# Key swaps moved around the third value unit, and a convolution's mean and variance moved into attention, on eight cores

## The chip, the cores and the metric

The kernel runs on all 8 cores of one Trainium2 chip. Every core runs the same program on its own tables and its own 128 of the 1,024 query rows. The metric is the device time in microseconds of the slowest core; lower is better.

## The reference, cut to what matters

Two transformer blocks run one after the other. The first one (an mLSTM, a windowed and a stick-breaking attention) is untouched. The second one has two branches on the same normed rows: a convolution branch and a sparse attention. The change lies between the projections and the end of this attention.

```python
def conformer_conv_branch(u, ln_g, ln_b, dw_w, dw_b, pw_out):
    a, gate = jnp.split(u, 2, axis=-1)
    h = a * jax.nn.sigmoid(gate)
    h = causal_depthwise_conv(h, dw_w, dw_b)      # 31 taps, 1024 channels
    h = layer_norm(h, ln_g, ln_b)                 # mean and variance over the channels
    h = jax.nn.silu(h)
    return h @ pw_out

# sparse attention, 8 heads, 2 key heads, 16 meta tokens, 1024 + 16 keys
q = rope(q); k = rope(k)                          # q_idx, k_idx choose 256 keys per row
logits = q @ k.T * HEAD_DIM ** -0.5 ; p = softmax(where(chosen, logits, -inf))
o = p @ v ; y_b = o @ attn_w_o

stream = stream + (g_a * y_a + g_b * y_b) @ w_merge_out
```

## The kernel before, in words

Each engine has one instruction stream written out by hand (`@block.sync`, `@block.tensor`, `@block.gpsimd`, `@block.scalar`, `@block.vector`), and semaphores tie them. An engine does its instructions in the order of the program text, so a wait holds back everything behind it on that engine. There is no planner.

**PSUM units.** The eight PSUM banks are used as four units of two banks. The list `order` (L1399) gives every product of TensorE a name, and its place in the list gives its unit, `(n + 3) % 4`. `begin(name)` makes TensorE wait until the unit's former tenant was released, `filled(engine, name)` makes an engine wait for the product, and `emptied(engine, name)` waits for its release.

**Keys, values and queries.** After the index scores are there, VectorE searches the threshold of the top 256 keys. Beside it TensorE makes the projections: `UG`, `UA` (the convolution's input), the keys `K00` to `K11` (two heads, two halves of 520 tokens), the values `V0` and `V1` (four tiles of 128 tokens each) and `V2` (only the 16 meta tokens; L1807 to L1814). Then come the key swaps `SK00` to `SK11` (L1815 to L1818), products with a permutation that exchange the halves of each head, as the rotary embedding needs. For each key half VectorE multiplies the raw keys by the cosines (L2240), the swapped ones by the sines (L2243) and adds (L2246). Its first step of this kind stands right behind the search; the second one needs `SK00`.

**Convolution.** GpSimd convolves channel tiles 0 to 2 and gates the second half of the input. VectorE convolves tiles 3 to 5 after the rotation of the keys, then rotates the queries, then convolves tiles 6 and 7 (`convolve`, L2221 to L2234). TensorE meanwhile projects the queries `Q0`, `Q1` and the gates `GA0` to `GB1`.

**Between convolution and attention.** The layer norm's mean comes from `CS` (`sum_rows` at L1832, the products at L1736): 16 matmul records against a matrix of ones. VectorE scales it (`c_mean`, L2276) and subtracts it from all 8 tiles (L2280), ScalarE squares (L2012), TensorE sums the squares (`CV`), ScalarE takes the root (L2014), VectorE the reciprocal (L2287) and multiplies (L2291). `LM`, the logits of the meta tokens, lies between `CS` and `CV` on TensorE (L1838, L1840).

**Attention.** Nine units of work `u` (8 heads and the two halo rows, `NU` = 9) run as a pipeline of three steps on TensorE: scores `L{u}` (L1855; L1853 for the halo unit), nine transposes of the probabilities of unit u-2 (L1862, L1864) and the product with the values for unit u-3 (L1879, L1882). VectorE makes the logits (L2299, L2300), their maximum (L2304), and for the unit before the reciprocal and the scaling (L2309, L2311). ScalarE takes the exponential (L2018), copies the transposes of unit u-2 out of PSUM (L2025, L2026) and the result of unit u-3 (L2035). In ScalarE's stream the exponential of unit u stands ahead of the copy of unit u-2.

**After attention.** TensorE makes `WO0`, `WO1` (the output projection), then `PW0`, `PW1` on the normed and activated convolution (eight Silu on ScalarE, L2038), the merge, and the feed-forward.

**Weights.** SyncE loads each weight chunk into a ring of three slots once the product three chunks back is made (`chunk_last`); the chunk for `GA0` waits for `V2`.

## Time and profile before

| what | us |
|---|---|
| three timed executions | 1187.41, 1204.01, 1313.03 (median 1204.01) |
| the profiled execution, its own time | 1187.05 |
| its span, core 5, the slowest of 8 | 1185.1 |
| spans of the other cores | 1174.4 to 1183.0 |
| granted TensorE clock, mean of a core | 0.954 to 0.961 |
| TensorE matmul busy | 1069.6 (90%) |
| VectorE busy | 649.5 (55%) |
| ScalarE busy | 406.2 (34%) |
| GpSimd busy | 223.9 (19%) |

The profile covers one execution on the slowest core. Its own time is 1.95 us above its span; the difference lies outside the first and the last instruction. Busy shares are means over all stages and say little of one stage. Times of a row are counted from the first instruction of the span.

### The profile page before, as it was taken

What the parts mean: (1) busy time and instruction counts of PE and PEld (TensorE: products, weight loads), DVE (VectorE), ACT (ScalarE), POOL (GpSimd) and SP (SyncE); (2) the same over time, 40 slices, a digit from 0 to 9 for tenths busy, and PEclk for the clock granted to TensorE, in tenths of its full rate; (3) what the DMA queues carried; (4) which work ended last, traced back from release to release, by engine and by line L of the source; (5) the groups of instructions that cost most, each with busy time, mean ns of one, the idle gap of its engine ahead of it and who ended that gap; (6) DMA issues with size and microseconds to landing.
All of it is one profiled execution on the core that took longest, in us unless ns stands there. A gap on an engine that the chain in (4) does not pass through costs nothing.

```text
span 1185.1 us, 17248 instructions; the slowest of 8 cores (1174.4 to 1185.1 us)
## 1 busy us (share of the span) xinstructions
PE 1069.6 (90%) x6947; PEld 933.0 (79%) x6947; DVE 649.5 (55%) x1213; ACT 406.2 (34%) x762; POOL 223.9 (19%) x346
## 2 busy tenths in 40 slices
PE   2799999999999789987899979999995799989987
PEld 2278999789997778776678877698895669979987
DVE  1854222364614699978655642899699550125521
ACT  3243232425416688887332231300000332011101
POOL 1000000000005499400330000068870000000000
PEclk9999999999999899999699988999998798989999
DMA  9734232232311000000640084160075001748754
GB/s 261 255 143 178 71 108 67 95 106 82 107 55 41 1 1 1 1 1 1 192 131 1 1 251 179 41 244 1 18 267 213 1 1 43 271 184 292 269 198 147
DMA packets 23070, 133.95 MB, mean 113 GB/s; under 512 B 3952, under 2 KB 4800, under 8 KB 17104
## 3 DMA queue, kind: packets, MB, share of 16 engines
q1 hardware_dynamic: 22480, 132.32, 32.3%
q8 instruction: 55, 0.90, 0.3%
q10 hardware_dynamic: 288, 0.54, 0.2%
q0 software_dynamic: 224, 0.01, 0.2%
q14 instruction: 23, 0.19, 0.1%
HBM read 131.80 MB, written 0.52 MB: 112 GB/s over the span
## 4 chain that ended last, share of the span: by engine, by line
PE 34%; DVE 13%; POOL 1%; ACT 1%; issue 1%; DMA 1%; POOLq 0%; DVEq 0%; ACTq 0%
PE ps L1703 12%; PE ps L1531 7%; DVE relu_dots L2161 3%; PE ps L1906 3%; PE ps L1812 3%; PE ps L1882 2%; DVE conv_T L2232 2%; DVE conv_sums L2232 2%; PE ps L1720 2%; PE ps L1786 1%; PE ps L1736 1%; POOL w_out_low L117 1%; DMA w_out<-in_w_out 1%; PE ps L1855 1%; PE ps L1864 1%
## 5 line engine op out<-in xcount | busy, mean ns | idle before, releaser
L549 DVE TENSOR_TENSOR w_in_low<-w_in_ring,w_in_high 128x1024 fp32r<-128x1024 f32 (+2 forms) x52 | 61.3, 1186 | 155.5 <-ACT w_in_high L438 155.1
L359 PE MATMUL ps<-w_in_high,h_split 128*128 128x256 f32 x672 | 146.1, 285 | 0.0
L359 PEld LDWEIGHTS ps<-w_in_high,h_split 128*128 128x128 f32 x672 | 114.3, 194 | 0.1
L1703 PE MATMUL ps<-own_h_T,weight_ring 128*128 128x130 f32 (+1 forms) x704 | 91.2, 294 | 5.5 <-DVE own_h_T L2080 4.2
L1703 PEld LDWEIGHTS ps<-own_h_T,weight_ring 128*128 128x128 f32 x704 | 90.0, 199 | 6.8 <-DVE own_h_T L2080 4.5
L1703 PE MATMUL ps<-h_T,weight_ring 128*128 128x130 f32 x704 | 80.6, 278 | 3.7 <-DVE h_T L2339 3.7
L364 PE MATMUL ps<-h_split,w_in_high 128*128 128x512 f32 (+2 forms) x288 | 82.3, 393 | 1.6 <-DVE h_split L542 1.6
L1703 PEld LDWEIGHTS ps<-h_T,weight_ring 128*128 128x128 f32 x704 | 80.4, 193 | 4.0 <-DVE h_T L2339 4.0
L438 ACT CAST w_in_high<-w_in_ring 128x1024 fp32r<-128x1024 f32 (+2 forms) x52 | 52.8, 1018 | 85.0 <-DMA w_in_ring<-in_w_in 84.9
L364 PEld LDWEIGHTS ps<-h_split,w_in_high 128*128 128x128 f32 (+2 forms) x288 | 52.1, 181 | 16.1 <-issue 1.8
L359 PE MATMUL ps<-w_in_low,h_split 128*128 128x256 f32 x224 | 64.0, 286 | 0.0
L359 PE MATMUL ps<-w_in_high,h_high_first 128*128 128x256 f32 x224 | 63.8, 285 | 0.0
L359 PE MATMUL ps<-w_in_low,h_high_first 128*128 128x256 f32 x224 | 63.4, 283 | 0.0
L1940 POOL TENSOR_TENSOR conv_T<-conv_T,conv_term 128x130 f32<-128x130 f32 x90 | 48.4, 538 | 7.5
L1254 DVE TENSOR_TENSOR_SCAN stick_a<-masks,stick_b 128x128 f32<-128x128 f32 (+7 forms) x32 | 47.7, 1490 | 1.1
L1906 PE MATMUL ps<-feed_forward_T,weight_ring 128*128 128x128 f32 x352 | 41.0, 281 | 5.0 <-DVE feed_forward_T L2344 5.0
L1906 PEld LDWEIGHTS ps<-feed_forward_T,weight_ring 128*128 128x128 f32 x352 | 40.8, 198 | 5.1 <-DVE feed_forward_T L2344 5.1
L359 PEld LDWEIGHTS ps<-w_in_low,h_split 128*128 128x128 f32 x224 | 43.7, 195 | 0.0
L359 PEld LDWEIGHTS ps<-w_in_low,h_high_first 128*128 128x128 f32 x224 | 43.0, 192 | 0.2 <-issue 0.2
L359 PEld LDWEIGHTS ps<-w_in_high,h_high_first 128*128 128x128 f32 x224 | 43.0, 192 | 0.2 <-issue 0.2
L533 POOL MEMSET minus_head_rows<- 128x512 bf16 x1 | 0.5, 529 | 224.9 <-DVE cu_T L559 224.9
L1937 POOL TENSOR_SCALAR conv_term<-gated_u,channel_columns 128x130 f32<-128x130 f32 x90 | 41.1, 457 | 8.8
(428 smaller groups left out, 2363.8 us busy)
## 6 DMA issues: line engine op xcount, KB each, us to landing
weight_ring<-in_win SPq DMA_DIRECT2D x12, 2048.0 KB, 8.2
w_in_ring<-in_w_in SPq DMA_DIRECT2D x44, 512.0 KB, 4.5
weight_ring<-in_up SPq DMA_DIRECT2D x11, 2048.0 KB, 8.1
weight_ring<-in_down SPq DMA_DIRECT2D x8, 1408.0 KB, 7.2
w_mod_shift_scale<-in_w_mod SPq DMA_DIRECT2D x3, 2048.0 KB, 24.0
w_mod_gate<-in_w_mod SPq DMA_DIRECT2D x4, 1024.0 KB, 7.9
w_out<-in_w_out SPq DMA_DIRECT2D x2, 2048.0 KB, 14.4
stream<-in_x SPq DMA_DIRECT2D x1, 4096.0 KB, 32.2
```

The source lines that it names most:

```text
L359: mm = nc.tensor.matmul(ps[:, b + i // 2, WIDE * (i % 2):WIDE * (i % 2 + 1)], h[:, k, P * i:P * (i + 1)], w, start=start, stop=stop)
L364: mm = nc.tensor.matmul(ps[0:width, b + g, :], w[:, first:first + width], h[:, k, :], start=start, stop=stop)
L438: nc.scalar.copy(w_tile(w_parts_in[0], v, k0, k1), w_tile(w_ring, v, k0, k1)).then_inc(wi_high, 1)
L549: nc.vector.tensor_tensor(w_tile(w_parts_in[1], v, k0, k1), w_tile(w_ring, v, k0, k1), w_tile(w_parts_in[0], v, k0, k1).bitcast(F32), ALU. ...
L1254: nc.vector.tensor_tensor_scan(e[:, ::-1], ones[:, 0:1].to_broadcast([P, w]), b[:, ::-1], 0.0, ALU.mult, ALU.add).then_inc(st_vec, 1)
L1531: mm = nc.tensor.matmul(ps[:, 2 * (i % 2) + s, :], y[:, k, :], wt[:, k, 512 * s:512 * (s + 1)], start=(k == 0 and n == 0), stop=(k == KT - ...
L1703: mm = nc.tensor.matmul(ps[:, b + j // 2, width * (j % 2):width * (j % 2 + 1)], w[:, k, P * j:P * (j + 1)], x[:, k, first:first + width], ...
L1812: mm = nc.tensor.matmul(ps[0:r, b + i % 4 // 2, 256 * (i % 2):256 * (i % 2 + 1)], hT[:, k, first:first + r], w[:, k, 2 * P:4 * P], start=( ...
L1906: mm = nc.tensor.matmul(ps[:, b, 0:P], w[:, k, :], actT[:, k, :], start=(k == 0), stop=(k == FT - 1))
L1937: nc.gpsimd.tensor_scalar(pool_term[:, :], x_t, w_t, 0.0, ALU.mult, ALU.add).then_inc(pool_step, 1)
L1940: ins = nc.gpsimd.tensor_tensor(y, y, pool_term[:, :], ALU.add)
L2232: step(nc.vector.scalar_tensor_tensor(y, x_t, w_t, y, ALU.mult, ALU.add))
```

## The change

The key swaps of head 0, `SK00` and `SK01`, are issued ahead of `V2`, and those of head 1 behind it; the places in `order` follow. `CS`, `LM` and `CV` leave the list: `LM` and `CS` get the last places of units 2 and 3, `CV` has no unit any more. On TensorE `LM` comes right behind the gates; then `L0` and `L1`; then `CS`, which waits for the convolution; then the rest of attention. The sum of squares (`variance`) is made at loop turn 5, between the transposes of unit 3 and the values' product of unit 2, into free columns of bank 7. ScalarE squares at turn 2, between the exponential of unit 2 and the copy of unit 0, and takes the root behind the whole attention loop. VectorE makes the meta logits and units 0 and 1 first, then the mean, then the scaling of unit 0, then the subtraction, and does the reciprocal and the multiplication with it behind the attention loop. Nothing is computed more or less often than before; the sums are the same.

```diff
@@ -1398,9 +1398,8 @@
...
                  + [f"DOT{h}" for h in range(NI + 1)] + ["HS"] + ["UG0", "HB0", "UA0", "HB1", "UG1", "HB2", "UA1", "HB3"]
-                 + ["K00", "K01", "HB4", "K10", "HB5", "K11", "V0", "V1", "V2",
-                    "SK00", "SK01", "SK10", "SK11", "Q0", "Q1", "GA0", "SQ0", "SQ1", "GA1", "GB0", "GB1", "CS",
-                    "LM", "CV"])
+                 + ["K00", "K01", "HB4", "K10", "HB5", "K11", "V0", "V1", "SK00", "SK01", "V2",
+                    "SK10", "SK11", "Q0", "Q1", "GA0", "SQ0", "SQ1", "GA1", "GB0", "GB1"])
         unit = {}
...
@@ -1409,6 +1408,9 @@
...
             used[(n + 3) % 4] += 1
+        for name, s in (("LM", 2), ("CS", 3)):
+            unit[name] = (s, used[s])
+            used[s] += 1
         before_attention = list(used)
...
@@ -1475,6 +1477,7 @@
...
         NU = NQ + 1
+        VARIANCE_AT, variance, var_full = 5, ps[:, 7, 256:256 + A], sem("var_full")
...
@@ -1804,7 +1807,14 @@
...
                             agree(4 + g)
+                def swap_keys(g):
+                    for half in range(2):
+                        emptied(pe, f"K{g}{half}")
+                        swap(f"SK{g}{half}", swap128, raw[:, g, H * half:H * (half + 1)])
+
                 for n in range(3):
+                    if n == 2:
+                        swap_keys(0)
                     b = begin(f"V{n}")
...
@@ -1812,10 +1822,7 @@
...
                     mm.then_inc(full(f"V{n}"), 1)
-                for g in range(NKV):
-                    for half in range(2):
-                        emptied(pe, f"K{g}{half}")
-                        swap(f"SK{g}{half}", swap128, raw[:, g, H * half:H * (half + 1)])
+                swap_keys(1)
                 for n in range(2):
...
@@ -1827,10 +1834,6 @@
...
                     project(f"GB{n}", 10 + n, hT_own, A0, A)
-                pe.wait_ge(conv_ready, KT - POOL_TILES)
-                pe.wait_ge(pool_conv, POOL_TILES)
-                sum_rows("CS", convT, A)
-
                 pe.wait_ge(keys_ready, NKV + NQ // 4)
...
@@ -1839,10 +1842,6 @@
...
                 mm.then_inc(full("LM"), 1)
-                pe.wait_ge(c_sq_done, 1)
-                sum_rows("CV", c_sq, A)
-                for s in (2, 3):
-                    pe.wait_ge(unit_free[s], before_attention[s])
                 for u in range(NU + 3):
...
@@ -1854,6 +1853,13 @@
...
                         mm.then_inc(full(f"L{u}"), 1)
+                    if u == 1:
+                        pe.wait_ge(conv_ready, KT - POOL_TILES)
+                        pe.wait_ge(pool_conv, POOL_TILES)
+                        sum_rows("CS", convT, A)
+                    if u == 2:
+                        for s in (2, 3):
+                            pe.wait_ge(unit_free[s], before_attention[s])
                     if 2 <= u < NU + 2:
...
@@ -1869,6 +1875,11 @@
...
                             pe.wait_ge(l_out, m)
+                        if u == VARIANCE_AT:
+                            pe.wait_ge(c_sq_done, 1)
+                            for k in range(KT):
+                                mm = nc.tensor.matmul(variance, ones, c_sq[:, k, :], start=(k == 0), stop=(k == KT - 1))
+                            mm.then_inc(var_full, 1)
                         for g in range(NKV) if halo(m) else (m // 4,):
...
@@ -2008,15 +2019,14 @@
...
                 gate(3, "GB1")
-                act.wait_ge(c_mid, 2)
-                nc.scalar.activation(c_sq[:, :, :], convT[:, :, :], ACT.Square).then_inc(c_sq_done, 1)
-                filled(act, "CV")
-                nc.scalar.activation(c_root[:, :], flat("CV", A), ACT.Sqrt, scale=1.0 / D, bias=eps_col).then_inc(free("CV"), 1)
                 for u in range(NU + 3):
...
                                              accum_out=l_sum[:, u % 3:u % 3 + 1]).then_inc(l_exp, 1)
+                    if u == 2:
+                        act.wait_ge(c_mid, 2)
+                        nc.scalar.activation(c_sq[:, :, :], convT[:, :, :], ACT.Square).then_inc(c_sq_done, 1)
                     if 2 <= u < NU + 2:
...
@@ -2033,6 +2043,8 @@
...
                             nc.scalar.copy(attT[:, m, 2:A], ps[:, 7, 0:P]).then_inc(l_out, 1)
+                act.wait_ge(var_full, 1)
+                nc.scalar.activation(c_root[:, :], variance, ACT.Sqrt, scale=1.0 / D, bias=eps_col).then_inc(c_rt, 1)
                 act.wait_ge(c_ln, 2)
...
@@ -2272,24 +2284,11 @@
...
-                filled(dve, "CS")
-                nc.vector.tensor_scalar(c_mean[:, :], flat("CS", A), 1.0 / D, None, ALU.mult).then_inc(c_mid, 1)
-                dve.wait_ge(c_mid, 1)
-                dve.sem_inc(free("CS"), 1)
-                dve.wait_ge(conv_ready, KT - POOL_TILES)
-                nc.vector.tensor_tensor(convT[:, :, :], convT[:, :, :], over_tiles(c_mean[:, :]), ALU.subtract).then_inc(c_mid, 1)
                 filled(dve, "LM")
...
                 dve.sem_inc(free("LM"), 1)
-                emptied(dve, "CV")
-                nc.vector.reciprocal(c_rstd[:, :], c_root[:, :]).then_inc(c_ln, 1)
-                dve.wait_ge(c_ln, 1)
-                dve.wait_ge(c_mid, 2)
-                dve.wait_ge(c_sq_done, 1)
-                nc.vector.tensor_tensor(convT[:, :, :], convT[:, :, :], over_tiles(c_rstd[:, :]), ALU.mult).then_inc(c_ln, 1)
-
                 for u in range(NU + 1):
...
@@ -2302,6 +2301,11 @@
...
                         nc.vector.tensor_reduce(l_max[:, u % 3:u % 3 + 1], p, AX.X, ALU.max, negate=True).then_inc(l_max_s, 1)
+                    if u == 1:
+                        filled(dve, "CS")
+                        nc.vector.tensor_scalar(c_mean[:, :], flat("CS", A), 1.0 / D, None, ALU.mult).then_inc(c_mid, 1)
+                        dve.wait_ge(c_mid, 1)
+                        dve.sem_inc(free("CS"), 1)
                     if u:
...
@@ -2309,7 +2313,16 @@
...
                         nc.vector.tensor_scalar(prob[:, m % 3, :], prob[:, m % 3, :], rec, None, ALU.mult).then_inc(l_prob, 1)
-
+                    if u == 1:
+                        dve.wait_ge(conv_ready, KT - POOL_TILES)
+                        nc.vector.tensor_tensor(convT[:, :, :], convT[:, :, :], over_tiles(c_mean[:, :]), ALU.subtract).then_inc(c_mid, 1)
+
+                dve.wait_ge(c_rt, 1)
+                nc.vector.reciprocal(c_rstd[:, :], c_root[:, :]).then_inc(c_ln, 1)
+                dve.wait_ge(c_ln, 1)
+                dve.wait_ge(c_mid, 2)
+                dve.wait_ge(c_sq_done, 1)
+                nc.vector.tensor_tensor(convT[:, :, :], convT[:, :, :], over_tiles(c_rstd[:, :]), ALU.mult).then_inc(c_ln, 1)
...
```

## Rows read from the trace of the kernel before

**Rows 1.** The chain that ended last: start us, us, engine, tile, line.

```profile
825.09 31.18 PE ps L1812 x144
...
924.69 1.08 ACT conv_squares L2012
...
940.15 1.25 ACT probs L2018 x2
941.55 0.91 ACT probs_T L2026
```

**Rows 2.** Timeline of PEld and PE: start, us, operation [idle before it <-releaser].

```profile
852.64 3.13 PEld L1812 LDWEIGHTS ps<-weight_ring,all_h_T 128*16 128x16 f32 x16 [0.33 <-issue]
...
856.20 3.77 PE L1728 MATMUL ps<-raw_heads,masks 128*128 128x260 f32 x16
```

**Rows 3.** Timeline of DVE, the rotation of the keys, first and last swapped half.

```profile
857.38 0.70 DVE L2243 TENSOR_TENSOR swapped_heads<-ps,rope_tables 128x520 f32<-128x520 f32 x1 [8.90 <-PE ps L1728]
...
864.37 0.69 DVE L2243 TENSOR_TENSOR swapped_heads<-ps,rope_tables 128x520 f32<-128x520 f32 x1
```

**Rows 4.** Timelines of DVE (starts of tiles 3, 4, 5, of the queries) and POOL (its last).

```profile
866.06 0.35 DVE L2227 TENSOR_SCALAR conv_T<-gated_u,channel_columns 128x130 f32<-128x130 f32 x1 [0.15 <-DVE keys_rotated L2246]
...
878.12 0.34 DVE L2227 TENSOR_SCALAR conv_T<-gated_u,channel_columns 128x130 f32<-128x130 f32 x1
...
888.84 0.34 DVE L2227 TENSOR_SCALAR conv_T<-gated_u,channel_columns 128x130 f32<-128x130 f32 x1
...
897.29 0.69 DVE L2255 TENSOR_TENSOR q_rotated<-q_raw,own_rope_tables 128x520 f32<-128x520 f32 x1
...
885.60 0.46 POOL L1940 TENSOR_TENSOR conv_T<-conv_T,conv_term 128x130 f32<-128x130 f32 x1
```

**Rows 5.** Busy time by stretch: us, five engines' busy time, clock, DMA share, GB/s.

```profile
866.00:878.00 12.00, 12.00 (x110) 12.00 (x109) 11.91 (x32) 1.19 (x2) 10.10 (x22) 1.00 0.72 251
```

**Rows 6.** Timeline of PE between convolution and attention.

```profile
919.10 3.83 PE L1736 MATMUL ps<-conv_T,masks 128*128 128x130 f32 x16 [12.97 <-DVE conv_T L2234]
922.73 2.09 PE L1838 MATMUL ps<-keys_rotated,q_rotated 128*128 128x16 f32 x16
```

**Rows 7.** Timeline of DVE between convolution and attention's third unit.

```profile
923.41 1.24 DVE L2280 TENSOR_TENSOR conv_T<-conv_T,conv_mean 128x1040 f32<-128x1040 f32 x1
...
929.36 0.97 DVE L2287 RECIPROCAL conv_rstd<-conv_root 128x130 f32<-128x130 f32 x1 [3.68 <-ACT conv_root L2014]
...
931.72 0.17 DVE L2299 COPY probs<-meta_logits 128x16 f32<-128x16 f32 x1
...
936.68 0.15 DVE L2309 RECIPROCAL small<-small 128x1 f32<-128x1 f32 x1
...
937.55 0.17 DVE L2299 COPY probs<-meta_logits 128x16 f32<-128x16 f32 x1
```

**Rows 8.** Timeline of PE in attention: values' product and scores, twice each.

```profile
944.39 3.78 PE L1882 MATMUL ps<-probs_T,values 128*128 128x128 f32 x16
947.96 3.16 PE L1855 MATMUL ps<-keys_rotated,q_rotated 128*128 128x512 f32 x4
...
952.44 2.05 PE L1882 MATMUL ps<-probs_T,values 128*128 128x128 f32 x16
954.33 1.88 PE L1855 MATMUL ps<-keys_rotated,q_rotated 128*128 128x512 f32 x4
```

**Rows 9.** Busy time by stretch, columns as in rows 5.

```profile
943.00:952.00 9.00, 9.00 (x38) 6.58 (x36) 2.14 (x5) 2.57 (x5) 0.00 (x0) 0.62 0.00 0
952.00:970.00 18.00, 18.00 (x113) 13.32 (x113) 12.59 (x19) 8.17 (x16) 0.00 (x0) 1.00 0.00 1
```

**Rows 10.** Timelines of ACT and PE behind attention.

```profile
992.51 1.28 ACT L2038 ACT_TABLE_LOAD   x1
993.81 3.20 ACT L2038 ACTIVATE conv_T<-conv_T,channel_columns 128x130 f32<-128x130 f32 x8
...
1009.74 14.48 PE L1703 MATMUL ps<-conv_T,weight_ring 128*128 128x130 f32 x128
```

## The prediction, made before the change was run

> **What bounds the kernel now.** I read the chain that ended last first, in order of time, because busy shares (TensorE 90%) are means over stages with different limits. Then I read each engine's timeline of the touched stretch, about 850 to 1010 us, and last the granted clock there. Four stages follow each other, each with another engine at its end.
>
> Stage one: the chain runs through the values' products [rows 1] into the key swaps [rows 2], and VectorE has stood still for 8.90 us for the first swap [rows 3]. So TensorE's order sets when VectorE starts again. Stage two: from 857.38 to 919.10 VectorE alone is the limit (key rotation, three tiles, queries, two tiles). TensorE has its gates ready early and then waits 12.97 us for the last tile [rows 6]; its projections are off the path here. Stage three: the norm of the convolution hands over between engines, mean, subtraction, squares, variance, root, reciprocal, and nothing of attention runs beside it. VectorE takes up attention's first unit at 931.72 [rows 7]. Stage four: once the first transposed probabilities are copied (ending at 941.55 + 0.91 = 942.46 [rows 1]), TensorE is the limit: from 943 to 970 it is busy for the whole 27 us, while VectorE has 14.7 and ScalarE 10.7 [rows 9].
>
> **Part 1, the swaps.** `V2` is small: its weight loads begin at 852.64 and the swaps at 856.20 [rows 2], so the swaps of head 0 can start 3.56 us earlier, and VectorE at 857.38 - 3.56 = 853.8. TensorE's total work is the same, and its projections have 13 us of slack later. Is the second head late? One half costs VectorE (864.37 - 857.38) / 3 = 2.33 us [rows 3], so it wants `SK10` at 853.8 + 4.7 = 858.5. TensorE: 852.64, two swaps of 3.77 / 4 = 0.94 each, `V2` 3.56, so `SK10` starts at 858.1, and VectorE can read it 1.18 us after the start (as 856.20 to 857.38), at 859.3. That is a new wait of 0.8 us; `SK11` is there in time. The rotation ends 3.56 - 0.8 = 2.8 us earlier.
>
> Not all of it reaches the end. While GpSimd convolves, a tile takes VectorE 878.12 - 866.06 = 12.06 us; later, with GpSimd done (last instruction 885.60), it takes 897.29 - 888.84 = 8.45 [rows 4]. GpSimd's end hardly moves, since its own work is as before. So the 2.8 us gained lie under it and do only 8.45 / 12.06 = 0.70 of the work: 1.9 to 2.0 us, less a little for GpSimd slowed somewhat longer. I take **1.9 us**; bounds 0 and 2.8. In the shared stretch VectorE is busy for 11.91 of 12 us and GpSimd for 10.10 [rows 5], so they slow each other and do not take full turns.
>
> The Trainium skill (SBUF — State Buffer, "Who interferes with whom") says the reverse of a mild slowdown: a VectorE instruction with two SBUF inputs contends with a GpSimd one that reads SBUF, and whichever comes second blocks fully. By that rule taken strictly an earlier start under GpSimd is worth nothing, and the sum would be 1.9 us smaller; by the rows it is 0.70. The rows decide the sum, and the rule is a rival below.
>
> Queues: `V2` now ends 1.9 us later, and SyncE's load of `GA0`'s weights waits for it. `Q0` and `Q1` (14 us of products) lie between, so nothing waits. `GB1` needs the unit that VectorE frees in the query rotation, which comes earlier too. Cost nothing.
>
> **Part 2, what leaves the handover.** `LM` (2.09 us and a small rest [rows 6]), `L0` and `L1` (1.88 each [rows 8]) now fit into the 13 us in which TensorE waits; even at the lower clock they take about 10, and after part 1 some 12 remain. So when the last tile is done (call it E, 919.10 now), VectorE goes on at once.
>
> I count the new order from E, with durations of before. VectorE: meta logits, two small instructions, 0.5 (my estimate from the 0.35 of a 130-column instruction [rows 4]). Units 0 and 1: 936.68 - 931.72 = 4.96 [rows 7], at 5.5. Meanwhile `CS` runs on TensorE from E to E + 3.83 [rows 6], so the mean doesn't wait, with 1.6 us to spare. Mean with its own completion 0.45 (estimate as above), scaling of unit 0 0.87 (937.55 - 936.68), subtraction 1.24 [rows 7]: 8.0. Unit 2: 2.48: 10.5. ScalarE: its exponential, 1.25 [rows 1], ends at 11.8; then the square, which now stands ahead of the first copy, 1.08: 12.9; the copy 1.06 (941.40 to 942.46): **E + 14.0**. Before it was 942.46 - 919.10 = 23.4. This stage gains **9.4 us**. Not 12.6, the whole distance from 919.10 to 931.72: 1.7 us of mean and subtraction and 1.1 of the square come back inside the pipeline's start, where VectorE and ScalarE are the limit. From the first copy on, the same units follow in the same order.
>
> **Part 3, what attention takes in.** The variance is 16 matmul records of 130 columns at turn 5, when TensorE is the limit and has no gap: its whole duration is paid. At full clock 16 x 14.48 / 128 = **1.8 us** [rows 10]; at the lower clock 3.83 [rows 6]. I take 1.8, because that stretch now runs at 1.00 [rows 9]. Its waits (the squares done long ago, the values' result copied) are met.
>
> **Part 4, what lies behind attention.** ScalarE's last copy is followed by the table load for the root 1.28, the root 0.4, VectorE's reciprocal 0.97 and multiplication 1.24, then eight Silu in 3.20 [rows 7, 10]; a second table load, 1.28, may fall in VectorE's turn or not: 7.1 to 8.4 us, done by about 1001 on the old time axis. `PW0` starts at 1009.74 [rows 10], behind the output projection. VectorE's release of `WO0` is wanted at about 1002, and its part is done at about 997. Cost nothing, cover some 9 us; without the projection the 5 us more than now would be paid.
>
> **Part 5, the clock.** The first values' product and the next scores run at about half clock, 3.78 and 3.16 us, later 2.05 and 1.88 [rows 8]; the stretch's granted clock is 0.62, a mixture of 2.4 and 1.2 GHz [rows 9]. This follows the stuttering start, in which TensorE waits for probabilities. The new start has such waits again (about E + 5.8 to 7, and 10 to 14). I leave this 3.0 us where it is; bounds: 3.0 less, if the steady part begins at full clock, or 3.0 more, a second such piece in it or at the output projection.
>
> **The sum.** 1.9 + 9.4 - 1.8 = 9.5 us, against the profiled execution's own time: 1187.05 - 9.5 = 1177.5, say **1178**. That execution lies at the lowest timed one (1187.41); their median, 1204.01, is 17 higher with no change at all. Bounds: largest gain 2.8 + 9.4 - 1.8 + 3.0 = 13.4 (1173.6), smallest 0 + 9.4 - 3.8 - 3.0 = 2.6 (1184.5).
>
> **Rivals.**
> *A, the clock is kinder (0.12).* Fewer waits before the steady part: the 13 us gap is partly filled with `LM`, `L0`, `L1`. For: the half-clock piece costs 3.0 us and could fall into the waits instead, where it costs nothing; the output projection may gain as much. Against: after `L3` TensorE waits again for over 4 us. Time 1178 - 3 to 1178 - 6: 1172 to 1175.
> *B, the overlap with GpSimd is worth nothing (0.13).* For: VectorE is 1.43 times slower beside it. Against: both make progress [rows 5]. Time 1178 + 1.9 = 1180, with a half-clock variance 1182. This is the result of the skill's port rule named above.
> *C, slower: the low clock holds through attention (0.06).* Place: TensorE, from the first values' product to the halo unit. Price: a unit at full clock takes 5.2 us (2.05 + 1.88 and about 1.3 of transposes); at half clock the ratio of rows 8 is 1.7 to 1.8, so some 3.8 us more for each unit. The 9.5 us are used up after two and a half units; with five units, 1178 + 19 = 1197. For: the pipeline now starts out of a TensorE that did little for 20 us. Against: in the kernel before the same start was followed by 1.00 from 952 on [rows 9].
> The Trainium skill (TensorE: Matmul & The Clock Gate, "Part 1: The HAM clock gate") says that the clock's two levels are set by how busy the array has been recently. By that rule C ends once the steady part has run for a while, which the 1.00 [rows 9] agrees with.
> *D, it doesn't take the norm off the path (0.05).* The scaling of unit 0 stands behind the mean, so if `CS` comes over 1.6 us later than counted, attention waits for it, and everything behind. Were it 4 us late, 1180.5.
>
> **How the numbers follow.** The forecast itself has 0.64, own range 1173.6 to 1184.5. A measured median can lie above the profiled level, as the 17 us of before show: 1204 - 9.5 = 1194.5. The range 1171 to 1196 takes in A, B, D, the bounds and that offset, and leaves out C and wider scatter. About 2% (24 us) is what a measurement of this kernel can tell from no change. No case reaches 24 us of gain from the profiled level; faster by over 2% happens only where a median of before as high as 1204 meets one near 1178 of after: 0.1. Slower by over 2% needs C in full and scatter: 0.03. Within 2%: 0.87.
>
> **What would show it.** Right: VectorE's wait for the first swap is 5.3 us instead of 8.90, with a small one of 0.8 for the third; the last tile ends about 1.9 us earlier; `LM`, `L0`, `L1` lie in TensorE's gap and VectorE has under 1 us between the last tile and unit 0; the first copy of transposes ends some 14 us after `CS` starts; TensorE has a piece of 1.8 us between transposes and values' product at turn 5 and no new gap; `PW0` follows the output projection without a wait. Wrong: a wait of VectorE for `CS`, a wait of `PW0` for the Silu, granted clock under 0.9 in attention's second half, or a last tile that does not move.

## The result and the profile after

The ratio of the changed kernel to the kernel before is **0.990**, with a 95% interval of 0.9881 to 0.9919: on 1187.5 us that is 9.6 to 14.1 us less, inside 2%. In some executions a part of the cores, and on two of the chips used further below cores 4 to 7 in every execution, ran at a lower TensorE clock and took longer, so ratios are taken over the other executions only and, on those two chips, the slowest of cores 0 to 3 is compared. Five executions of each kernel were timed. Of the changed kernel's, 1304.4, 1194.81, 1194.73, 1175.09 and 1174.68 us, the ratio uses the last two; of the kernel before, whose median of five is 1188.51, it uses three. The forecast was 1178, in a range from 1171 to 1196. The plain median of the changed kernel, 1194.73, lies in that range only through the allowance made there for scatter, and above the median before; what carries the result is the ratio, from five executions in all.

I read core 5, the core of the rows before; the slowest core of this execution is core 7. From the list of all cores, with span and mean granted clock:

```profile
core 5: 1174.3 us, clock 0.960
...
core 7: 1192.8 us, clock 0.932
```

Core 5 went from 1185.1 to 1174.3 us, 10.8 less. I cut the touched stretch at four instructions that both kernels have: ScalarE's copy of the second value unit, TensorE's first product for the mean (`CS`), the end of ScalarE's first copy of transposed probabilities, and the first product of the output projection.

| core 5, us | before | after | difference |
|---|---|---|---|
| start to the copy of `V1` | 852.75 | 852.27 | -0.5 |
| copy of `V1` to `CS` | 66.35 | 64.60 | -1.8 |
| `CS` to the end of the first copy | 23.36 | 13.66 | -9.7 |
| first copy to the output projection | 50.09 | 51.25 | +1.2 |
| output projection to the end | 192.55 | 192.52 | 0.0 |

Core 5 is not typical in the fourth row. In the mean of all eight cores the stretches changed by -1.8, -10.0 and +1.9 us, and the output projection up to `PW0` by +0.3: 9.6 us less in all.

**The swaps.** Timelines of PE and DVE, core 5 after (start us, us, operation, idle before it and its releaser):

```profile
852.07 1.92 PE L1731 MATMUL ps<-raw_heads,masks 128*128 128x260 f32 x8
853.92 3.63 PE L1822 MATMUL ps<-weight_ring,all_h_T 128*16 128x256 f32 x16
857.47 2.02 PE L1731 MATMUL ps<-raw_heads,masks 128*128 128x260 f32 x8
```

```profile
853.15 0.70 DVE L2255 TENSOR_TENSOR swapped_heads<-ps,rope_tables 128x520 f32<-128x520 f32 x1 [5.10 <-PE ps L1731]
...
858.66 0.70 DVE L2255 TENSOR_TENSOR swapped_heads<-ps,rope_tables 128x520 f32<-128x520 f32 x1 [0.56 <-PE ps L1731]
...
862.86 0.35 DVE L2239 TENSOR_SCALAR conv_T<-gated_u,channel_columns 128x130 f32<-128x130 f32 x1 [0.15 <-DVE keys_rotated L2258]
...
874.83 0.57 DVE L2239 TENSOR_SCALAR conv_T<-gated_u,channel_columns 128x130 f32<-128x130 f32 x1
...
886.62 0.34 DVE L2239 TENSOR_SCALAR conv_T<-gated_u,channel_columns 128x130 f32<-128x130 f32 x1
```

The wait of 8.90 us [rows 3] is 5.10 now, and the small new wait for the third half is there, 0.56 us. Read against the copy of `V1`, the first swapped half comes 3.75 us earlier and tile 3 begins 2.7 us earlier (862.86 - 852.27 = 10.6, before 866.06 - 852.75 = 13.3 [rows 4]). Only 1.8 us of that arrive at `CS`. Tile 3 takes 12.0 us as before; tile 4, which took 10.7 [rows 4], now lies almost wholly beside GpSimd and takes 11.8. GpSimd itself ends 33.2 us behind the copy of `V1` and did so at 33.3 before.

The slower pace has a pattern. Beside GpSimd one VectorE instruction of three takes 0.63 us instead of 0.35, and it is the one that starts together with GpSimd's addition (GpSimd's times are rough). Core 5 after, DVE and POOL:

```profile
863.63 0.63 DVE L2244 SCALAR_TENSOR_TENSOR conv_sums<-gated_u,channel_columns,conv_sums 128x130 f32<-128x130 f32 x1
864.19 0.35 DVE L2244 SCALAR_TENSOR_TENSOR conv_T<-gated_u,channel_columns,conv_T 128x130 f32<-128x130 f32 x1
```

```profile
863.65 0.46 POOL L1951 TENSOR_TENSOR conv_T<-conv_T,conv_term 128x130 f32<-128x130 f32 x1
```

**The handover.** Timelines of PE, DVE and ACT, core 5 after:

```profile
903.96 1.85 PE L1841 MATMUL ps<-keys_rotated,q_rotated 128*128 128x16 f32 x16
...
906.12 3.68 PE L1854 MATMUL ps<-keys_rotated,q_rotated 128*128 128x512 f32 x8
916.87 3.83 PE L1739 MATMUL ps<-conv_T,masks 128*128 128x130 f32 x16 [7.08 <-DVE conv_T L2246]
```

```profile
917.25 0.17 DVE L2298 COPY probs<-meta_logits 128x16 f32<-128x16 f32 x1
...
922.22 0.28 DVE L2306 TENSOR_SCALAR conv_mean<-ps 128x130 f32<-128x130 f32 x1
...
923.52 1.23 DVE L2318 TENSOR_TENSOR conv_T<-conv_T,conv_mean 128x1040 f32<-128x1040 f32 x1
924.67 0.17 DVE L2298 COPY probs<-meta_logits 128x16 f32<-128x16 f32 x1
```

```profile
927.27 1.16 ACT L2025 ACTIVATE probs<-probs,small 128x1040 f32<-128x1040 f32 x1 [3.68 <-DVE small L2303]
...
928.43 1.05 ACT L2029 ACTIVATE conv_squares<-conv_T 128x1040 f32<-128x1040 f32 x1
...
929.53 1.00 ACT L2036 COPY probs_T<-ps 128x1024 f32<-128x1024 f32 x1
```

The meta logits and the first two scores lie in what was a wait of 12.97 us [rows 6]; 7.08 are left of it. VectorE starts unit 0 at 917.25, 0.4 us after the last tile, where it was 12.6 [rows 7]. The mean does not wait: `CS` ends at 920.70 and is read at 922.22. Unit 2 begins 7.8 us behind `CS`, and the squares stand between the exponential and the copy, as counted.

**Attention and what follows.** Timelines of PE and ACT, core 5 after:

```profile
930.67 0.37 PE L1868 MATMUL ps<-masks,probs 128*16 128x128 f32 x1 [4.06 <-ACT probs_T L2036]
930.84 1.91 PE L1870 MATMUL ps<-masks,probs 128*128 128x128 f32 x8
...
933.40 3.43 PE L1893 MATMUL ps<-probs_T,values 128*128 128x128 f32 x16
936.67 1.88 PE L1854 MATMUL ps<-keys_rotated,q_rotated 128*128 128x512 f32 x4
...
967.86 0.27 PE L1868 MATMUL ps<-masks,probs 128*16 128x128 f32 x1 [1.72 <-ACT probs_T L2036]
...
977.93 3.58 PE L1893 MATMUL ps<-probs_T,values 128*128 128x8 f32 x16
981.78 17.36 PE L1706 MATMUL ps<-attention_T,weight_ring 128*128 128x130 f32 x128 [0.26 <-ACT attention_T L2042]
998.97 14.48 PE L1706 MATMUL ps<-conv_T,weight_ring 128*128 128x130 f32 x128
```

```profile
981.74 1.28 ACT L2047 ACT_TABLE_LOAD   x1
983.04 0.37 ACT L2047 ACTIVATE conv_root<-ps,col 128x130 f32<-128x130 f32 x1
983.42 1.28 ACT L2050 ACT_TABLE_LOAD   x1
985.72 3.20 ACT L2050 ACTIVATE conv_T<-conv_T,channel_columns 128x130 f32<-128x130 f32 x8 [1.01 <-DVE conv_T L2325]
```

TensorE has no gap from 930.67 to 966. Two pieces are at the lower clock level: the start (1.91 and 3.43 us for what takes 1.04 and 2.05 elsewhere), and the end (3.58, then 17.36 for the output projection against 14.48 for as many matmuls right behind it). The second of these pieces was there before as well, PE of core 5 before:

```profile
988.70 3.58 PE L1882 MATMUL ps<-probs_T,values 128*128 128x8 f32 x16
992.55 17.36 PE L1703 MATMUL ps<-attention_T,weight_ring 128*128 128x130 f32 x128 [0.26 <-ACT attention_T L2032]
```

The forecast had the output projection only as a place where a new such piece could come, and did not see that one was there. The norm's rest runs beside the output projection and is done at 988.9, ten us ahead of `PW0`.

### The profile page after: what moved, and what is told of

Same layout as the page of the kernel before. It is cut to its first block and busy times, and to the rows that moved or that the text cites. A ratio compares the mean times of both kernels' runs of the same rounds, so it can differ in the third digit from the quotient of the medians.

```text
span 1192.8 us, 17247 instructions; the slowest of 8 cores (1169.2 to 1192.8 us)
## 1 busy us (share of the span) xinstructions
PE 1088.3 (91%) x6947; PEld 948.2 (79%) x6947; DVE 651.9 (55%) x1213; ACT 407.0 (34%) x762; POOL 223.4 (19%) x346
## 5 line engine op out<-in xcount | busy, mean ns | idle before, releaser
L359 PE MATMUL ps<-w_in_high,h_split 128*128 128x256 f32 x672 | 155.0, 299 | 0.0
L359 PEld LDWEIGHTS ps<-w_in_high,h_split 128*128 128x128 f32 x672 | 123.4, 212 | 0.1
L364 PE MATMUL ps<-h_split,w_in_high 128*128 128x512 f32 (+2 forms) x288 | 88.9, 420 | 1.6 <-DVE h_split L542 1.6
L364 PEld LDWEIGHTS ps<-h_split,w_in_high 128*128 128x128 f32 (+2 forms) x288 | 57.1, 198 | 16.9 <-issue 1.8
L359 PE MATMUL ps<-w_in_low,h_split 128*128 128x256 f32 x224 | 68.7, 307 | 0.0
L359 PE MATMUL ps<-w_in_high,h_high_first 128*128 128x256 f32 x224 | 63.8, 285 | 0.0
L359 PEld LDWEIGHTS ps<-w_in_low,h_split 128*128 128x128 f32 x224 | 49.8, 222 | 0.0
L1534 PE MATMUL ps<-w_out_high,y_high 128*128 128x512 f32 x128 | 41.0, 401 | 2.8 <-POOL w_out_low L117 2.8
## 6 DMA issues: line engine op xcount, KB each, us to landing
weight_ring<-in_up SPq DMA_DIRECT2D x11, 2048.0 KB, 10.2
w_mod_shift_scale<-in_w_mod SPq DMA_DIRECT2D x3, 2048.0 KB, 23.2
w_out<-in_w_out SPq DMA_DIRECT2D x2, 2048.0 KB, 15.2
```

The lines of the kernel that those rows point to most:

```text
L359: mm = nc.tensor.matmul(ps[:, b + i // 2, WIDE * (i % 2):WIDE * (i % 2 + 1)], h[:, k, P * i:P * (i + 1)], w, start=start, stop=stop)
L364: mm = nc.tensor.matmul(ps[0:width, b + g, :], w[:, first:first + width], h[:, k, :], start=start, stop=stop)
L1534: mm = nc.tensor.matmul(ps[:, 2 * (i % 2) + s, :], y[:, k, :], wt[:, k, 512 * s:512 * (s + 1)], start=(k == 0 and n == 0), stop=(k == KT - ...
```

## The experiments

All runs are measured with the same marks, and each cell gives the smallest and largest of the cores in us: all eight, but cores 0 to 5 for the changed kernel and cores 0 to 3 from change_again on. The last column is the time from the output projection's first product to that of `PW0`. The chips differ from each other, so whole times are compared only within a group that ran together: the four kernels from swap_only on, the four from change_again on, and late_wide, change_third and the two gp_one_tile kernels.

| kernel | `V1` to `CS` | to the first copy | to the output projection | it, to `PW0` |
|---|---|---|---|---|
| before | 66.4 to 66.5 | 23.4 to 25.3 | 46.9 to 50.4 | 15.9 to 17.2 |
| changed | 64.5 to 64.7 | 13.7 | 50.2 to 51.5 | 17.0 to 17.2 |
| swap_only | 63.7 to 64.6 | 22.1 to 25.2 | 45.5 to 50.9 | 16.5 to 18.4 |
| norm_only | 65.5 to 66.6 | 13.7 | 50.2 to 51.5 | 17.2 to 18.2 |
| square_behind | 63.8 to 65.3 | 11.0 to 12.7 | 47.2 to 51.3 | 16.8 to 18.5 |
| var_gap | 63.5 to 64.7 | 13.7 | 47.0 to 51.0 | 16.1 to 18.1 |
| change_again | 64.3 to 64.5 | 13.7 | 50.2 to 51.5 | 16.7 to 18.0 |
| late_norm | 64.2 to 64.6 | 11.5 to 11.6 | 45.0 to 46.6 | 16.1 to 18.2 |
| warm_start | 64.2 to 64.6 | 13.7 | 48.2 to 50.9 | 16.1 to 18.2 |
| wide_halo | 64.1 to 64.6 | 13.7 | 51.1 to 51.3 | 14.6 to 15.6 |
| late_wide | 64.5 to 64.6 | 11.6 | 45.4 to 48.7 | 14.4 |
| change_third | 64.5 to 64.6 | 13.7 | 46.8 to 51.5 | 16.1 to 17.4 |
| gp_one_tile_before | 60.2 | 23.2 to 23.7 | 50.2 to 51.1 | 16.2 to 17.1 |
| gp_one_tile_swap | 57.5 | 22.0 to 24.2 | 45.2 to 50.5 | 15.9 to 17.3 |

### One part alone: swap_only and norm_only

```diff
 # swap_only: the kernel before, with
-"V0", "V1", "V2", "SK00", "SK01", "SK10", "SK11"
+"V0", "V1", "SK00", "SK01", "V2", "SK10", "SK11"
 # and the products in this order; norm_only: the changed kernel with the old order here
```

> The kernel before with only the swaps of head 0 ahead of the third value unit. My theory (three terms that add): from ScalarE's copy of the second value unit to the mean's first product the stretch shortens from 66.4 to 64.6 us on every core, everything behind it is as before (23.4 us to the first copy of transposes), so the time falls by 1.8 us (ratio 0.9985). Rival, the swaps do nothing by themselves because of GpSimd's share of the port: 66.4 stays and the ratio is 1.000.

> The changed kernel with the swaps put back behind the third value unit; mean, squares and variance stay where the change puts them. My theory: 66.4 us from the values' copy to the mean's first product as before, then 13.7 us to the first copy of transposes instead of 23.4, attention 1.2 to 1.8 us longer by the variance, ratio 0.992 to 0.993. Rival, the two parts need each other (the meta logits and two score products do not fit in TensorE's gap without the earlier swaps): over 14.5 us to the first copy.

The marks show both parts in their place. With the swaps alone `V1` to `CS` is 63.7 to 64.6; with the norm alone it is 65.5 to 66.6, and the first copy comes 13.66 us behind `CS` on every core: the parts don't need each other. The whole time agrees for the norm, ratio 0.9926 (0.9900 to 0.9952, three executions), and is **inconclusive for the swaps**: 0.9997 (0.9984 to 1.0010) holds no effect, and 0.9985 at its edge. The cut to `CS` is seen, but in whole times of 1214 us at a mean clock of 0.92 to 0.94 its 1.8 us were not told from zero. The time behind `CS` moved by more than that from core to core (22.1 to 25.2, and 45.5 to 50.9): the first values' product takes 2.05 us on the three cores with 45.5 to 46.7, and 3.45 to 3.78 on the other five.

### What the earlier swaps are worth without GpSimd: the two gp_one_tile kernels

```diff
-for tap in range(TAPS):
+for tap in range(TAPS if j == 0 else 2):      # GpSimd, tiles 1 and 2 cut short
```

> The kernel before, with GpSimd convolving its first tile in full and its tiles 1 and 2 with two taps only (the other 29 taps of these two tiles are left out), so that GpSimd is idle while VectorE rotates the keys and convolves. My theory: a tile of VectorE takes 8.5 us from the first on, and from the copy of the second value unit to the mean's first product it is some 59 us instead of 66.4.

> The same as the run before it, with the swaps of head 0 moved ahead of the third value unit. My theory, that only 0.7 of the earlier start is kept because it lies under GpSimd's convolution: without GpSimd the stretch shortens by 2.7 us against the run before it, where it was 1.8 with GpSimd. Rival, something else on VectorE or TensorE keeps back a part: 1.8 us here too.

Both kernels leave out 29 of the 31 taps of GpSimd's tiles 1 and 2, so they do not compute the reference and only this stretch is read. It is 60.20 us without and 57.46 with the earlier swaps, on four cores within 0.03: **2.74 us**, where it is 1.8 with GpSimd at work. Core 0 of the kernel with the swaps in the old place shows tile 3 and tile 4 at the same pace, 8.46 us (DVE; starts of both):

```profile
861.14 0.35 DVE L2227 TENSOR_SCALAR conv_T<-gated_u,channel_columns 128x130 f32<-128x130 f32 x1 [0.15 <-DVE keys_rotated L2246]
...
869.60 0.34 DVE L2227 TENSOR_SCALAR conv_T<-gated_u,channel_columns 128x130 f32<-128x130 f32 x1
```

So what VectorE gains under GpSimd's work counts 1.8 / 2.74 = 0.65, and the rest is lost to the two engines slowing each other. The absolute expectation, some 59 us, was 1.2 too low.

### The squares' place: square_behind

```diff
 # ScalarE, turn 2
-Square(c_sq) ahead of the copies of the transposes of unit 0
+Square(c_sq) behind them
```

> The changed kernel with one instruction moved: ScalarE's squares stand behind the first copy of the transposes instead of ahead of it. My theory: this square is on the path to the first copy, which comes 12.6 us after the mean's first product instead of 13.7, and the whole is about 1.0 us shorter. Rival, VectorE's logits of the next unit bound the start: the copy is earlier but the values' products and the end of attention are not, change under 0.3 us.

Five cores have the first copy at 12.7 us behind `CS`, one at 12.55, and two at 11.7 and 11.0, where `CS` itself began late (64.9 and 65.3 us behind the copy of `V1`). It was 13.66 on all of these cores of the changed kernel, so the 1.0 us of the squares was on the path. Core 5, ACT: the squares stand behind the copy, and the next exponential is delayed by them instead.

```profile
932.03 1.00 ACT L2033 COPY probs_T<-ps 128x1024 f32<-128x1024 f32 x1
932.93 1.07 ACT L2045 ACTIVATE conv_squares<-conv_T 128x1040 f32<-128x1040 f32 x1
934.13 1.17 ACT L2025 ACTIVATE probs<-probs,small 128x1040 f32<-128x1040 f32 x1
```

The ratio to before, 0.9893 (0.9870 to 0.9915), cannot be told from the changed kernel's 0.990, which was taken on another chip, so the whole microsecond is not shown in a time. One thing came along that was not expected: the first values' product runs at full clock, 2.05 us, on five of the eight cores, where the changed kernel has it at 3.4 to 3.8.

### The variance's place: var_gap

```diff
 # TensorE
-turn 5, between transposes and values' product: 16 products of the variance, into bank 7
+turn 9, ahead of the transposes of the last head: the same, into unit 1, free by then
```

> The changed kernel with the variance's 16 products moved from turn 5 to turn 9, ahead of the transposes of the last head, where TensorE waits 1.72 us for ScalarE in every trace so far; it has a unit of its own there. My theory: at turn 5 it is paid in full (1.8 to 2.0 us at full clock), in the gap it costs at most 0.3, so attention is about 1.6 us shorter (from the first copy to the output projection some 49.6 instead of 51.25). Rival, TensorE was not the limit at turn 5: no change, or slower since the last copies wait.

Core 2 of it, PE, at turn 9:

```profile
972.70 1.96 PE L1741 MATMUL ps<-conv_squares,masks 128*128 128x130 f32 x16
974.58 0.27 PE L1873 MATMUL ps<-masks,probs 128*16 128x128 f32 x1
```

The wait of 1.72 us is gone, filled by the variance. From the first copy to the output projection it is 47.0 to 51.0 where the changed kernel has 50.2 to 51.5 (means 48.9 and 51.2). The spread has a cause that can be counted: the cores at 47 to 48 have the last halo product at 1.95 to 2.42 us, those at 51.0 have it at 3.58. At 51.0 the expected 1.6 us are not to be seen: on these three cores the scores of unit 4 ran at the lower level as well (2.88 to 2.99 us, where the changed kernel's core 5 has 1.88). Late_norm, below, shows the place without that disturbance.

### The clock: warm_start and wide_halo, against change_again

```diff
 # warm_start, TensorE, turn 3, behind the wait for the probabilities
+for k in range(16):
+    nc.tensor.matmul(ps[:, 7, 0:A], ones, q_rot[:, k % NQ, :], start=True, stop=True)
 # wide_halo, the values' products of the halo unit
-n, at0 = (8, 8 * g) if halo(m) else (P, 0)     # 8 columns for each key head
+n, at0 = (P, P * g) if halo(m) else (P, 0)     # all 128, two copies pick what is used
```

> The changed kernel itself, unedited, as the one to compare with on this chip. My theory: ratio to the kernel before 0.989 to 0.992, as 1.8 + 9.7 - 1.9 us and about 1 us less at the lower clock. Rival, the gain hangs on the chip: on one whose clock is granted lower, ratio over 0.995.

> The changed kernel with 16 further matmuls of 130 columns at turn 3, in TensorE's wait of 4.1 us for the first copy; they write columns of bank 7 that the values' product overwrites, so the result stays. Theory one, the lower clock at the first values' product comes from that wait and the thin work before it: the product takes 2.05 instead of 3.4 to 3.8 us and the transposes ahead of it 1.04 instead of 1.9, the whole 2.0 to 2.6 us shorter. Theory two, the clock there is set by the longer gap before the mean's product: no change in these durations, and the added products, if they overrun the wait, cost up to 1 us.

> The changed kernel with the two halo products (36 matmul records of 8 columns each) made 128 columns wide, and one copy more of 0.2 us. Theory one, these thin products let the clock fall at the end of attention: the last one takes 2.05 instead of 3.58 us and the output projection's first 128 matmuls 14.5 to 15 instead of 17.3, some 3 to 4 us shorter. Theory two, the waits of 1.7 and 0.5 us before them do it: durations as they are, 0.2 us longer.

Whole times of this group and the next in us, medians of 8 to 11 executions: the device time, and the slowest of cores 0 to 3, from which the last two columns are taken (in brackets a 95% interval, by resampling the executions).

| kernel | device time | slowest of cores 0 to 3 | less than before | less than changed |
|---|---|---|---|---|
| before | 1245.39 | 1204.0 | | |
| change_again | 1237.71 | 1193.1 | 10.9 (8.5 to 13.4) | |
| warm_start | 1234.53 | 1191.1 | 12.9 | 2.0 (0.5 to 4.1) |
| wide_halo | 1236.16 | 1188.2 | 15.8 | 4.9 (2.8 to 7.1) |
| late_norm | 1229.14 | 1185.2 | 18.8 | 7.8 (4.8 to 10.2) |
| before, second group | 1263.25 | 1190.4 | | |
| change_third | 1257.41 | 1179.2 | 11.2 (9.0 to 14.5) | |
| late_wide | 1248.41 | 1170.7 | 19.7 | 8.5 (5.6 to 12.1) |

Core 1 of warm_start, then core 1 of change_again, PE at turn 3:

```profile
931.30 3.85 PE L1868 MATMUL ps<-q_rotated,masks 128*128 128x130 f32 x32 [1.54 <-DVE probs L2318]
...
936.48 2.05 PE L1896 MATMUL ps<-probs_T,values 128*128 128x128 f32 x16
```

```profile
934.70 0.27 PE L1868 MATMUL ps<-masks,probs 128*16 128x128 f32 x1 [4.07 <-ACT probs_T L2036]
...
936.28 3.56 PE L1893 MATMUL ps<-probs_T,values 128*128 128x128 f32 x16
```

The first values' product takes 2.05 us on all eight cores of warm_start, against 3.4 to 3.8 on all eight of change_again, and the first copy stays at 13.66. **Theory one holds** there: with work in the wait of 4.1 us the product behind it is at full clock, with the wait empty it is not. How much of it is due to the wait and how much to the thin work before it was not separated. The gain is smaller than expected. In the mean of the four cores the stretch from the first copy to the output projection is 49.5 us instead of 50.9, 1.3 less where 2.0 to 2.6 were forecast, because the added products overrun the wait: on core 1 they start only when the probabilities are there, 1.54 us into it, and end at 935.15, 1.5 us behind the first copy (933.68).

Core 1 of wide_halo, then core 1 of change_again, PE at the end of attention:

```profile
981.39 2.05 PE L1893 MATMUL ps<-probs_T,values 128*128 128x128 f32 x16
983.76 15.25 PE L1706 MATMUL ps<-attention_T,weight_ring 128*128 128x130 f32 x128 [0.32 <-ACT attention_T L2043]
```

```profile
980.88 3.58 PE L1893 MATMUL ps<-probs_T,values 128*128 128x8 f32 x16
984.73 18.20 PE L1706 MATMUL ps<-attention_T,weight_ring 128*128 128x130 f32 x128 [0.26 <-ACT attention_T L2042]
```

and the stretches ahead of and in the output projection, the same two (columns as in rows 5):

```profile
975.00:984.00 9.00, 8.23 (x64) 7.23 (x62) 0.00 (x0) 2.02 (x7) 0.00 (x0) 1.00 0.01 2
984.00:1000.00 16.00, 16.00 (x137) 16.00 (x137) 3.61 (x4) 5.86 (x11) 0.00 (x0) 0.94 0.37 132
```

```profile
976.00:985.00 9.00, 8.29 (x53) 7.97 (x53) 0.00 (x0) 1.30 (x4) 0.00 (x0) 0.75 0.00 0
985.00:1001.00 16.00, 16.00 (x115) 16.00 (x116) 2.91 (x3) 5.84 (x11) 0.00 (x0) 0.79 0.23 70
```

TensorE has about as much busy time in both (8.23 and 8.29 of 9 us). Behind the products of 8 columns the granted clock fell, behind those of 128 it stayed at 1.00 through this stretch, and the wide group takes 2.05 us, not more than 0.1 above the narrow one at full clock. The waits ahead of these products are the same in both, 1.7 and 0.45 us, so theory two falls. The last product takes 2.05 us on all eight cores. The output projection shrinks by 2.3 us (14.6 to 15.6 instead of 16.7 to 18.0, means 15.2 and 17.5). Attention itself stays where it was (51.1 to 51.3), as these cores have a longer piece at the lower level at its start: 3.78 us for the first values' product on all four, 3.38 to 3.78 in change_again. Theory one holds; the marks give 1.9 us in the mean, less than the 3 to 4 expected, and the whole time of cores 0 to 3 gives 4.9, with an interval that holds 3 to 4 and not 1.9. That difference is not explained.

The change itself gives 10.9 us here on cores 0 to 3, ratio 0.991, as in the first theory of its expectation (0.989 to 0.992). By device time it is 0.994.

### All of it: late_norm and late_wide, against change_third

```diff
 # late_norm: var_gap, and
-if u == 2: Square(c_sq)                # ScalarE
+if u == 5: Square(c_sq)
-if u == 1: convT -= mean               # VectorE
+if u == 4: convT -= mean
 # late_wide: late_norm and wide_halo
```

> The changed kernel with three moves together: the variance in TensorE's gap at turn 9, ScalarE's squares at turn 5 and VectorE's subtraction of the mean at turn 4, so that nothing but the mean itself is left in the pipeline's start. My theory: the first copy of transposes ends 11.4 to 11.8 us after the mean's first product (13.66 now), and attention is 1.7 us shorter, together 3.8 us off the changed kernel: ratio to the kernel before 0.986 to 0.988. Rival, after the start TensorE and not the other two sets the time, and an earlier start is lost to the lower clock: no better than the changed kernel.

> The changed kernel with the three moves of the late norm and the halo products of 128 columns together. My theory: first copy of transposes 11.55 us after the mean's first product, attention from there 45.2 us at full clock, output projection 14.6 to 15.6 us: 6 us less than the changed kernel, ratio to the kernel before 0.984 to 0.986. Rival, the clock's lower stretch is only put elsewhere (the output projection or the merge), ratio 0.987 or more.

> The changed kernel unedited once more, as the one to compare with on the chip of these runs: ratio to the kernel before 0.989 to 0.992, 13.66 us to the first copy.

Late_norm's first copy comes at 11.55 us, and attention takes 45.0 to 46.6: at full clock and with the variance in the gap, TensorE's part is 45.0 us. On these four cores the first values' product runs at full clock, 2.05 us; the wait ahead of it is 0.4 to 2.0 us instead of 4.07. It is 7.8 us faster than the changed kernel (ratio to before 0.984) where 3.8 were expected (0.986 to 0.988). By the marks the copy is 2.1 us earlier and attention 5.4 shorter; the variance accounts for 1.9 of that, and the other 3.5 are pieces at the lower clock level that are gone, which the expectation had not counted. The rival, that an earlier start is lost to the lower clock, falls.

Core 0 of late_wide, PE:

```profile
922.32 0.27 PE L1873 MATMUL ps<-masks,probs 128*16 128x128 f32 x1 [1.96 <-ACT probs_T L2033]
...
923.81 2.05 PE L1893 MATMUL ps<-probs_T,values 128*128 128x128 f32 x16
...
967.61 14.59 PE L1708 MATMUL ps<-attention_T,weight_ring 128*128 128x130 f32 x128 [0.32 <-ACT attention_T L2040]
```

The output projection takes 14.42 us to `PW0` on all four cores. On cores 2 and 3 the first values' product still ran at the lower level (3.78 us, and scores of 3.11). The unedited change_third has the reverse on its core 0: the lower level fell ahead of the wait and the product took 2.05. So a part of the gain depends on when the clock falls. Late_wide is 8.5 us faster than the changed kernel and 19.7 faster than the one before on cores 0 to 3, ratio 0.984 as expected (0.984 to 0.986); by device time it is 0.988. It is the best version of those in its group.

## Why the prediction was right, step by step

- **What bounds it.** The four stages and their limits are confirmed. The projections beside VectorE's convolution were indeed off the path: `V2` ends later, and nothing waited for it.
- **The swaps, 1.9 us.** 1.8 by the marks. The waits were 5.10 (5.3 forecast) and 0.56 (0.8). The factor for work under GpSimd was 0.70 by the rows and 0.65 by experiment. Rival B falls: the runs show 1.8 of 2.74 us, so over a whole stretch the loss is a third, not all. The Trainium skill (SBUF — State Buffer, "Who interferes with whom") describes the port pair that VectorE and GpSimd share as an exclusive lock. The trace agrees in so far as one VectorE instruction of three is lengthened, by 0.28 us; that an earlier start is then worth nothing, as the prediction drew from it for its rival, is not what the runs show.
- **The handover, 9.4 us.** 9.7. Each term stands where it was put: 0.4 for the meta logits, the mean without a wait (1.5 us to spare, 1.6 forecast), 1.7 us of VectorE and 1.0 of ScalarE that come back in the pipeline's start. square_behind shows the latter by itself. The 0.3 us come from roundings of my small instructions and hand-offs. Rival D falls.
- **The variance, 1.8 us.** The group lasts 1.96 at full clock, of which 0.1 overlaps what follows, and it is paid in full, as var_gap and late_norm show from the other side.
- **Behind attention, nothing.** The chain took 7.2 us and ended 10 us before it was wanted.
- **The clock, 3.0 us left where they are.** This is the term that was sized wrong. At the start about as much is lost as before (2.7 us instead of 3.3), but the forecast missed that 4.5 us more were and are lost at the end of attention: 1.6 us in the last halo product and 2.9 in the output projection. As it is in both kernels it cancels, so the sum was not hurt; that is luck, as the prediction had not counted it. On core 5 the stretch from the first copy to the output projection grew by 1.2, that is 1.9 of variance less 0.7 of clock; in the mean of the eight cores it grew by 1.9, and nothing was gained by the clock. Rival C did not come: the clock is 1.00 from 937 to 976 us. Of the signs of being wrong, a granted clock under 0.9 in attention's second half, there is a part: 0.61 from 976 to 982, with 0.91 for the whole half; before it was 0.67 in the matching six us and 0.91 for the half, so it is the old piece.
- **Rival A, the clock is kinder.** The two times that the ratio uses, 1174.68 and 1175.09, lie at the upper end of its range of 1172 to 1175. Its mechanism is not seen in the profiled execution: 0.7 us on core 5, nothing in the mean, and the output projection gained nothing (17.36 us in both). No trace was taken of the two executions that gave these times, so it stays open whether it played a part there. late_norm and wide_halo show that the clock had more to give, 3.5 and 2.3 us.
- **The sum.** 9.5 us forecast; on core 5 the marks give 1.8 + 9.7 - 1.2 = 10.3, its span 10.8; the mean of the eight cores' marks is 9.6; cores 0 to 3 of the two later chips give 10.9 and 11.2; the ratio 9.6 to 14.1. The forecast of the effect lies just under that interval.

What stays open: the ratio's middle, 12 us, is 1 to 2 us more than the marks account for, and the slowest core of each execution is another one each time. By device time the change was worth only 7.7 and 5.8 us on the two later chips, and why is open, as no trace of the kernel before was taken there. And the swaps' 1.8 us were seen at `CS`, not in a whole time.

## What to carry to other kernels

When a chain of hand-overs between engines stands between two stages, count first what the next stage can do without it; here two units of scores fit into a wait of 13 us. What is pushed into the next stage should go past its start-up, too: the squares and the subtraction still cost 2.1 us there, and the variance 1.9 us that a gap four turns later had room for. A gain on VectorE that lies under GpSimd's work should be counted at its slower rate.

## What the runs showed of the hardware

The end of attention was at the 1.2 GHz level in part (0.75 over 9 us) although TensorE had matmuls for 8.29 of them; before the clock fell it had done a group of products with 8 moving columns. The same products made 128 columns wide took 2.05 us instead of 1.95 to 3.58, and the clock stayed at 2.4 GHz. In the output projection behind them this was worth 2.3 us. The Trainium skill (TensorE: Matmul & The Clock Gate, "Part 1: The HAM clock gate") ties the level to how busy the array has been recently. The trace agrees for the start, where 16 needless matmuls (32 records, 3.85 us), issued into a wait of 4.1 us, made the next group of products 2.05 us instead of 3.56; they overran the wait by 1.5 us, which took back a part. At the end of attention the busy time by matmul records, 8.29 and 8.23 of 9 us, does not tell the two kernels apart, and the granted clock, 0.75 and 1.00, does.

Beside GpSimd's convolution a tile of VectorE takes 12.0 us and alone 8.46; the difference sits in every third instruction, 0.63 us instead of 0.35.
